# Output projection: third and fourth tile as one Strassen unit, with the sums of the merged rows in place and x loaded behind it

## The edit

Tiles 2 and 3 become one more unit of 7 products (`X_O`), by the code of the input projection. VectorE makes the four sums of quarters of the merged rows in place in `ma`, ScalarE and VectorE split them into `o_hi` and `o_lo`, and GpSimd makes the sums and low parts of the weights. The four sums share three places (`o_hi[4]` is `o_hi[3]`) that lie where `h_res` lies, so x is loaded when the sixth product is done. The weights of tiles 4 to 7 are split when the last operand is made from `ma`.

```diff
+X_O, S_O = XU, S_WO + 4
+O_LO = {3: 5, 2: 6, 5: 7, 4: 9}
@@ gpsimd
-            for n in range(S_AOUT, S_WOB):
+            for n in range(S_AOUT, S_O):
...
+            for n in range(3):
+                unit_sum(X_O, n)
+            for k in range(4):
+                unit_low(X_O, k)
+            pool.sem_inc(w_hi, RAW)
+            pool.sem_inc(w_split, RAW)
+            unit_sum(X_O, 3)
+            for k in range(4, STEPS):
+                unit_low(X_O, k)
             pool.wait_ge(mg_hi, KT)
             pool.wait_ge(mg_lo, KT)
+            pool.wait_ge(xs_hi, 9)
+            pool.wait_ge(xs_lo, 9)
             for j in range(8):
                 n = S_WOB + j
-                split(j % RAW, n, std_loads(n), E_WOB - 3, wo_h[:, j, :], wo_l[:, j, :])
+                split(j % RAW, n, std_loads(n), None, wo_h[:, j, :], wo_l[:, j, :])
@@ tensor
-            group8(G_WO + 2, S_WO + 4, MG)
-            group8(G_WO + 3, S_WO + 6, MG)
+            for k in range(STEPS):
+                unit_product(X_O, k)
@@ scalar
-            act.wait_ge(mm, done(S_WO - 1))
+            act.preload_act_table_set("natural_log_exp_and_others")
+            wo_out(0)
+            o_high(3)
+            o_high(2)
+            o_high(5)
+            unit_high(X_O, 0)
+            unit_high(X_O, 1)
+            wo_out(1)
+            unit_high(X_O, 2)
+            o_copy(0, 0, a)
+            unit_high(X_O, 3)
+            unit_high(X_O, 4)
+            o_copy(2, 2, a)
+            o_high(4, slice(0, 2))
+            o_high(4, slice(2, 4))
+            unit_high(X_O, 5)
+            o_copy(3, 3, c)
+            unit_high(X_O, 6)
+            act.wait_ge(xw_pm, x_done(X_O, 5))
             act.dma_start(h_res[:], xT).then_inc(xa_ld, 16)
+            o_copy(1, 6, a)
...
+            for u in range(2):
+                o_square(u)
@@ vector
             dve.memset(gbuf[:, 3, :], 0.0).then_inc(wo_sum, 1)
...
+            F11, F12, F21, F22 = (ma[:, KHALVES[h], HALVES[t]] for h in range(2) for t in range(2))
+            dve.wait_ge(mg_hi, KT)
+            dve.wait_ge(mg_lo, KT)
+            dve.tensor_tensor(F11, F12, F11, ALU.subtract).then_inc(xs_sum, 1)
+            dve.wait_ge(xs_sum, 9)
+            dve.tensor_tensor(F12, F22, F12, ALU.subtract).then_inc(xs_sum, 1)
+            dve.wait_ge(xs_sum, 10)
+            dve.tensor_tensor(F22, F22, F11, ALU.subtract).then_inc(xs_sum, 1)
+            dve.wait_ge(xs_sum, 11)
+            dve.tensor_tensor(F21, F21, F22, ALU.subtract).then_inc(xs_sum, 1)
+            wo_add(0)
+            o_low(3)
+            o_low(2)
+            o_low(5)
+            wo_add(1)
+            a, b, c = XBANKS[X_O]
+            o_add(0, 1, b, "e1")
+            dve.wait_ge(xw_pm, x_done(X_O, 2))
+            o_low(4, slice(0, 2))
+            o_low(4, slice(2, 4))
+            o_add(3, 4, a, "e3")
+            o_add(2, 5, c, "e4")
+            wo_add(2)
+            wo_add(3)
```

More of the change, by code:

```diff
@@ L82 @@
 G_WO, S_WO = 29, 36
-G_WOB, S_WOB = 33, 44
+G_WOB, S_WOB = 32, 44
+X_O, S_O = XU, S_WO + 4
 G_FFN, S_FFN = 39, 52
@@ L174, in build @@
         sgm, _ = place("sgm", [P, 8, HT], F32, a_Y)
+        o_hi = {i: place(f"o_hi{i}", [P, QK, HT], F32R, at_)[0]
+                for i, at_ in ((2, a_C1), (3, a_C1 + 16 * T), (5, a_D + 16 * T))}
+        o_lo = {i: place(f"o_lo{i}", [P, QK, HT], F32R, at_)[0]
+                for i, at_ in ((2, a_C1 + 8 * T), (3, a_C1 + 24 * T), (5, a_D + 24 * T))}
+        o_hi[4], o_lo[4] = o_hi[3], o_lo[3]
         silu, _ = place("silu", [P, T], F32, a_Q)
@@ L465, in x_loads @@
         def x_loads(v):
-            return 16 * (U_SLOTS // RAW + v)
+            return 16 * (U_SLOTS // RAW + v) if v < XU else std_loads(S_O)
         XBANKS = [(2, 1, 0)]
-        while len(XBANKS) < XU:
+        while len(XBANKS) < XU + 1:
             a_, b_, c_ = XBANKS[-1]
@@ L513, in x_row @@
         def x_row(v, r):
+            if v == X_O:
+                return mix[:, 2 + r // 2, HALVES[r % 2]]
             return x_rows(v, r, 1).rearrange("p a n -> p (a n)")
@@ L525, in x_operand, with o_operand @@
             return (xn_h, xn_l)[part][:, QK * kh + kk, at_:at_ + HC]
+        def o_operand(i, part, kk, s):
+            if i in o_hi:
+                return (o_hi, o_lo)[part][i][:, kk, s * HC:(s + 1) * HC]
+            kh, th = {0: (0, 0), 1: (1, 0), 6: (1, 1)}[i]
+            at_ = th * HT + s * HC
+            return (mg_h, mg_l)[part][:, QK * kh + kk, at_:at_ + HC]
         def gate_stored(e, v):
@@ L672, in std_weights @@
                 for n in range(a, b):
+                    if n == S_O + RAW:
+                        sp.wait_ge(xw_op, 4 * X_O + 3)
+                        sp.wait_ge(xw_lo, STEPS * X_O + 1)
+                    elif n == S_O + RAW + 1:
+                        sp.wait_ge(xw_op, 4 * X_O + 4)
+                        sp.wait_ge(xw_lo, STEPS * X_O + 3)
+                    elif n == S_O + RAW + 3:
+                        sp.wait_ge(xw_lo, STEPS * X_O + 6)
                     sp.wait_ge(w_split, n - RAW + 1)
@@ L969, in _ @@
                     product_add(PRODUCT_ADD[n])
+            for n in range(3):
[7 more added lines that the diff above has]
+                unit_low(X_O, k)
             pool.wait_ge(mg_hi, KT)
             pool.wait_ge(mg_lo, KT)
+            pool.wait_ge(xs_hi, 9)
+            pool.wait_ge(xs_lo, 9)
             for j in range(8):
                 n = S_WOB + j
-                split(j % RAW, n, std_loads(n), E_WOB - 3, wo_h[:, j, :], wo_l[:, j, :])
+                split(j % RAW, n, std_loads(n), None, wo_h[:, j, :], wo_l[:, j, :])
+            pool.wait_ge(xw_pm, x_done(X_O, 6))
             for j in range(HL):
@@ L1219, in unit_bank @@
                     taken(pe, G_U + 4 + k)
+                elif v == X_O and k < 2:
+                    taken(pe, G_WO + k)
                 elif k == 0:
@@ L1225, in unit_bank @@
                     x_evicted(pe, v, "e1")
-                elif k == 3 and v:
+                elif k == 3 and 0 < v < XU:
                     x_evicted(pe, v - 1, "e2")
@@ L1246, in unit_product @@
                     pe.wait_ge(xs_lo, OPERAND_AT[i])
+                if v == X_O and 2 <= i <= 5:
+                    pe.wait_ge(xs_lo, O_LO[i])
                 unit_bank(v, k)
@@ L1251, in unit_product @@
                             out = pe.matmul(ps[:, 2 * n + s, 0:HC], XRINGS[q % RING][wa][:, kk * P:(kk + 1) * P],
-                                            x_operand(i, xb, kk, s),
+                                            (o_operand if v == X_O else x_operand)(i, xb, kk, s),
                                             start=(i < 3 and kk == 0 and m == 0), stop=(kk == QK - 1 and m == 2),
@@ L1386, in _ @@
             group8(G_WO + 1, S_WO + 2, MG)
-            group8(G_WO + 2, S_WO + 4, MG)
-            group8(G_WO + 3, S_WO + 6, MG)
+            for k in range(STEPS):
+                unit_product(X_O, k)
+            pe.sem_inc(mm, RAW)
+            pe.sem_inc(ps_free[(G_WO + 2) % 2], 1)
             def mix_stat(c):
@@ L1404, in _ @@
                     free_set(pe, g)
+                    if c == 0:
+                        x_evicted(pe, X_O, ("e5", "e7")[half])
                     for m in range(2):
@@ L1654, in unit_high @@
             def unit_high(v, k):
-                if v >= XU:
-                    return
                 q = STEPS * v + k
@@ L1660, in unit_high @@
                     act.wait_ge(mm, done(U_SLOTS - HL + q // 2))
+                elif v == X_O and k in (0, 2):
+                    act.wait_ge(mm, done(S_O - HL + k // 2))
                 elif q >= RING:
@@ L1897, in unit_out @@
                 unit_turn(v, 3)
-                unit_high(v + 1, 0)
+                if v + 1 < XU:
+                    unit_high(v + 1, 0)
                 unit_turn(v, 4)
-                unit_high(v + 1, 1)
+                if v + 1 < XU:
+                    unit_high(v + 1, 1)
                 unit_turn(v, 5)
@@ L1907, in unit_out @@
                 unit_turn(v, 6)
-                unit_high(v + 1, 2)
+                if v + 1 < XU:
+                    unit_high(v + 1, 2)
             unit_high(0, 0)
@@ L1952, in _ @@
                 act.activation(mg_h[:, m, :], ma[:, m, :], ACT.Copy).then_inc(mg_hi, 1)
-            act.wait_ge(mm, done(S_WO - 1))
-            act.dma_start(h_res[:], xT).then_inc(xa_ld, 16)
[L1957 to L1966, removed]
+            act.preload_act_table_set("natural_log_exp_and_others")
@@ new lines, in o_high @@
+            def o_high(i, ks=slice(0, QK)):
[3 more added lines that the diff above has]
+            def wo_out(u):
+                g = G_WO + u
+                act.wait_ge(mm, done(S_WO + 2 * u + 1))
+                act.wait_ge(wo_sum, 1)
+                act.activation(t3(gbuf[:, 1 + u, :]), pset(g), ACT.Square).then_inc(wo_sq, 1)
+                act.activation(t3(mix[:, u, :]), pset(g), ACT.Copy,
```

(38 more changed lines are left out.)

## The program it belongs to

```python
merged = sigmoid(gate_a) * a_out + sigmoid(gate_b) * b_out
m = merged @ w_o                         # 1024 x 1024
h = x + rms_norm(m, n_mix_post)
f = square(relu(rms_norm(h, n_ffn_pre) @ w_up)) @ w_down
out = h + rms_norm(f, n_ffn_post)
```

## Baseline

| what | value |
|---|---|
| median of 3 runs | 1490.85 us |
| profiled execution, its own time | 1489.76 us |
| span of the profiled execution | 1487.9 us |
| TensorE busy | 1468.9 us (99%) |
| VectorE / ScalarE / GpSimd busy | 1015.3 / 642.1 / 839.2 us |
| share of TensorE in the chain that ended last | 97% |
| first matmul of tile 0, last of tile 3 to first of tile 4 | 726.6, about 772.1 us |

### Its profile

How to read it: one execution, slowest core, us unless ns; L and a number is a source line. 1 busy time by engine, 2 the same in 40 slices (tenths; PEclk the granted TensorE clock), 3 DMA queues, 4 the chain that set the end, 5 groups by cost and what they waited for, 6 DMA issues and landing times.

```text
span 1487.9 us, 28397 instructions
## 1 busy us (share of the span) xinstructions
PE 1468.9 (99%) x11360; PEld 1450.5 (97%) x11360; DVE 1015.3 (68%) x1264; ACT 642.1 (43%) x939; POOL 839.2 (56%) x572
## 2 busy tenths in 40 slices
PE   8999999999999999999999999999999999999996
PEld 5999999999999999999999999999999999999996
DVE  7999989967545725576715976666656766564856
ACT  6533444346444641130223956556656332332333
POOL 3477776787546652358475454555555655554556
PEclk9999999999999999999999999999999999999998
DMA  6013333321355357621421144566759575454634
GB/s 218 22 44 100 108 114 115 138 71 56 127 191 175 100 203 274 228 66 48 163 67 48 41 152 158 200 243 223 253 195 330 199 281 195 142 208 157 228 107 171
DMA packets 110093, 229.16 MB, mean 154 GB/s; under 512 B 8960, under 2 KB 20992, under 8 KB 108304
## 3 DMA queue, kind: packets, MB, share of 16 engines
q1 hardware_dynamic: 95296, 204.30, 39.5%
q10 hardware_dynamic: 14672, 23.09, 4.5%
HBM read 154.41 MB, written 72.95 MB: 153 GB/s over the span
## 4 chain that ended last, share of the span: by engine, by line
PE 97%; POOL 1%; ACT 0%; DVE 0%; issue 0%; DMA 0%; POOLq 0%; SPq 0%; DVEq 0%
PE ps L1499 40%; PE ps L1251 28%; PE ps L1037 15%; PE ps L1425 3%; PE ps L1412 3%; PE ps L1085 2%; PE ps L1178 1%; PE ps L1183 1%; PE ps L1194 1%; PE ps L1180 1%; POOL fac L1020 1%; PE ps L1161 0%; PE ps L1166 0%; PE ps L1208 0%; POOL fac L1022 0%
## 5 line engine op out<-in xcount | busy, mean ns | idle before, releaser
L1499 PE MATMUL ps<-tx_l,w_h 128*128 128x258 f32 x960 | 271.3, 283 | 0.0
L1499 PE MATMUL ps<-tx_h,w_h 128*128 128x258 f32 x960 | 271.3, 283 | 0.0
L1499 PE MATMUL ps<-tx_h,w_l 128*128 128x258 f32 x960 | 271.1, 282 | 0.0
L1007 POOL TENSOR_TENSOR w_l<-raw,w_h 128x512 fp32r<-128x512 f32 x120 | 184.2, 1539 | 147.3 <-ACT w_h L2066 146.9
L1499 PE MATMUL ps<-fx_l,w_h 128*128 128x258 f32 x720 | 203.7, 283 | 0.0
L1499 PE MATMUL ps<-fx_h,w_h 128*128 128x258 f32 x720 | 203.4, 282 | 0.0
L1499 PE MATMUL ps<-fx_h,w_l 128*128 128x258 f32 x720 | 203.4, 282 | 0.0
L1499 PEld LDWEIGHTS ps<-tx_h,w_h 128*128 128x128 f32 x960 | 181.4, 189 | 0.0
L1499 PEld LDWEIGHTS ps<-tx_l,w_h 128*128 128x128 f32 x960 | 181.4, 189 | 0.0
L1499 PEld LDWEIGHTS ps<-tx_h,w_l 128*128 128x128 f32 x960 | 181.2, 189 | 0.0
L2066 ACT ACTIVATE w_h<-raw 128x512 fp32r<-128x512 f32 x120 | 75.7, 631 | 185.6 <-PE ps L1499 177.5
(11 more groups left out here) (406 smaller groups left out, 4323.4 us busy)
## 6 DMA issues: line engine op xcount, KB each, us to landing
raw<-wseq_dram SPq DMA_DIRECT2D x260, 256.0 KB, 3.1
quad_scratch<-quad_h SPq DMA_DIRECT2D x16, 774.0 KB, 3.6
tx_h<-quad_scratch SPq DMA_DIRECT2D x12, 1032.0 KB, 10.7
tx_l<-hidden_scratch SPq DMA_DIRECT2D x12, 1032.0 KB, 12.9
gate_scratch<-gst SPq DMA_DIRECT2D x10, 1032.0 KB, 5.2
hidden_scratch<-hq_g SPq DMA_DIRECT2D x8, 1032.0 KB, 6.9
hidden_scratch<-stg_b SPq DMA_DIRECT2D x6, 1032.0 KB, 6.9
hq_g<-hidden_scratch SPq DMA_DIRECT2D x6, 1032.0 KB, 13.3
```

Source lines behind the costliest of these rows:

```text
L1007: pool.tensor_tensor(lo, src, hi.bitcast(F32), ALU.subtract).then_inc(q_lo, 1)
L1499: out = pe.matmul(ps[:, 2 * n + s, 0:HC], RINGS[q % RING][wa][:, kk * P:(kk + 1) * P], OPS[x][xb][:, QK * kh + kk, at_:at_ + HC], start=(i ...
```

## Measured

The edit cost 1.1% of the run time.

The kernel after takes 1506.34 us, the median of 5 runs (1505.73 to 1507.53), beside 1490.85 us before (5 runs, 1489.81 to 1491.51): the ratio is 1.0106, with an interval of 1.0091 to 1.0121. The change costs 15.5 us.

A forecast was written before the change was run, and what follows sets the result against it. The prediction took TensorE, busy without a gap from 726 to 823 us, to bound the kernel. Its sum was 1490.85 - 2.5 + 3.1 + 0.8 = about 1492.2 us; it predicted 1492.0 us, range 1489.3 to 1495.5.

The forecast's parts named there:

- no difference as the likeliest case: Whole kernel: time within 0.2% of before, chance 0.65; faster by over 0.2% 0.08, slower by over 0.2% 0.27.
- TensorE's saving: Tiles 2 and 3: four half groups of 22.74 us become a unit of 20.2 us, at most 2.5 us less.
- The stall ahead of the first product: Unit's start: product due at about 749.4 us starts near 752.5 after VectorE, ScalarE, GpSimd chain; TensorE stands about 3.1 us.
- The splits of tiles 4 to 7: Behind the unit: GpSimd's splits start at about 767.5 us, not 763.4, and end near 787; some 0.8 us lost.
- The x load: Behind the unit: the later load of x has time until 800 us; no loss entered in the sum.
- The prediction's strongest case for a slowdown: VectorE and GpSimd hold each other up, x delays tiles 4 to 7's weights: stalls 4 and 3 us, 1495.5 us; slower 0.27.

## Looking back

### Why the prediction was wrong

The prediction was 1492.0 us, with a range of 1489.3 to 1495.5 and no difference as the likeliest case; measured were 1506.34 us against 1490.85, slower by 15.5 us.

**The main cause.** The kernel is slower since TensorE waits for weights that GpSimd prepares too late. VectorE's new sums and low parts (each two SBUF inputs of 2064 elements) and GpSimd's weight sums and low parts hold each other up, so that GpSimd's 1.3 us operations take mostly 3.3 us, TensorE waits 6.22 us for the unit's first weight, and it runs on at 1.2 GHz for a while. With VectorE's operations cut to 8 of 516 columns (a kernel for timing only, as its output is not the block's), GpSimd's took 1.3 us, the wait and the slow clock behind it were gone, the stretch from tile 0 to tile 4 fell by 8.0 us, and the kernel was 5.1 us over before in place of 15.5. The second cause is the load of x, which delayed the first of the four weight slots issued beside it by some 10 us. With x loaded later alone the kernel was 11.7 us over before. With both causes lifted it was 1.6 us over.

**TensorE's saving: right.** Two groups of 72 matmuls over 344 tokens, 22.74 us together, against a unit of 20.2 were to give 2.5 us. With the weights in time the stretch from tile 0 to tile 4 took 42.84 us and not 45.46, 2.6 us less.

**The stall ahead of the first product: the step that failed first.** It was put at 3.1 us, by a chain of VectorE's third sum, three high parts on ScalarE, the weight's high part (at 751) and then 1.5 us of GpSimd. ScalarE was not the one to wait for: it had that high part ready at 750.56 us, which is 21.9 us behind the first matmul of tile 0. The prediction had put it at 24.4, and the product was due at 22.7. The error was that GpSimd was taken to be free for the low part and as quick as alone. It had three weight sums ahead of the low part in its own order, all beside wide VectorE operations, came to the low part at 754.41 and took 3.32 us. With ScalarE's weight parts put first, the high part was ready almost 8 us before GpSimd came to the low part, and the wait stayed at 6.22 us. Whether the first low part ahead of the three sums would have been soon enough was not tried. The contention was allowed for in VectorE's sums (3.4 us at most) and forgotten in the other engine of the pair.

**What a wait costs: left out.** The same stretch took 50.82 us after the change and 42.84 with the wait gone, so the wait of 6.22 us cost 7.98; in three more kernels with the same wait it cost 8.3 to 9.0. What comes on top, 1.8 to 2.8 us, is the restart and the granted clock, here 0.50 in the 3 us around the restart and 0.77 in the next 2. It changed with how long the clock stayed low behind the restart. The Trainium skill ("TensorE: Matmul & The Clock Gate", part on the HAM clock gate) has the same two levels, 1.2 GHz after idling and 2.4 GHz when busy; that the slow stretch comes on top of the wait, the trace shows. Waits of 0.2 to 1.7 us left the clock at 1.00.

**The splits of tiles 4 to 7: right in kind, too small.** That GpSimd starts to split their weights later than before was put at 0.8 us. With x out of the way it cost 2.1 us in five short waits, as GpSimd needs about 2.4 us for a slot that TensorE uses up in 1.9.

**The x load: put at nothing, since it "has time until 800 us".** That is so, and beside the point: what counts is what it holds up. A weight slot is loaded four splits before GpSimd wants it. Before the change the same load of 13.3 us ran where GpSimd waited 3.2 us for TensorE before each slot: a slot took 9.0 us to land beside it, and was wanted only 20.2 us after its issue (735.09 to 755.32). Now the load runs where four splits are over in 9.1 us (776.93 to 786.04) and a slot takes 13.1 to land: GpSimd waited 4.07 us for it and TensorE 4.38 us for GpSimd, with the clock at 0.50 again afterwards. With x loaded some 12 us later (counted from the first matmul of tile 0), the waits in these tiles fell from 5.2 to 2.1 us and the stretch from 56.63 to 51.68 us. How the two loads share the DMA engines, the queues show: while both had work, from 780 to 788 us, 100 packets of x (33 KB each) and 98 of weights (2 KB each) went. For each of the 16 engines a slot has 9 packets and x has 9, so one for one the slot ends only when x does; x landed 13.1 us after its issue, the slot too. The Trainium skill ("DMA: Bandwidth & Descriptors", section "Queues, rings and completion order") says that an engine goes round its queues a packet at a time; the equal counts agree.

**A third wait was not seen at all.** With the unit in place of two groups, tiles 4 to 7 took group numbers one lower, and with them the other set of PSUM banks. So the first FFN group wants the banks of the group just finished, and TensorE waits 1.71 us for ScalarE to empty them. With the last two halves exchanged, the same 1.71 us moved to the group where the same set now met itself, and the time stayed (1506.07 us). With both causes above lifted and the sets exchanged for all of these tiles the kernel fell by 1.65 us more, from 1492.61 to 1490.96, even with before (ratio 0.9997).

**The prediction's strongest case for a slowdown** named both true causes (the two engines holding each other up, and x delaying weights), and sized them at 4 and 3 us. They were 8.0 us from tile 0 to tile 4, and in tiles 4 to 7 5.2 us of waits, late splits included, and the slow clock behind them. The range ended 10.8 us too low.

What stays open: of the 10.4 us won with the narrow operations, about 8 are the first wait and its clock, and they are GpSimd's 3.3 us beside 1.3, since nothing else was outstanding there. The rest lies behind the first product, where the operands of the later products also came sooner, and no run parts the two. That the two engines take turns by whole instructions is read from their durations alone.

### What to carry to other kernels

Where work moves to VectorE while GpSimd is on the path to TensorE, cost both engines as one, as they were here: add their durations in that stretch, and follow GpSimd's own order up to the operation that TensorE waits for. A transfer with time to spare still has to be placed by what else is being loaded beside it, and how far ahead of its use that is loaded. A saving of 2.5 us on an engine that is 99% busy is gone at the first wait, and a wait of 4 to 6 us is to be entered with the slow clock that follows; renumbering groups calls for a look at which neighbours now share banks.

### What the runs showed of the hardware that was not expected

- VectorE (2.24 us alone) and GpSimd (1.1 to 1.3 us alone) each take 3.0 to 3.4 us for most operations when both stream from SBUF, for some 20 us on end.
- A 256 KB load took some 13 us beside a 4.1 MB load from another queue, where the kernel's median is 3.1 us; the two queues sent packets one for one, 98 of 2 KB and 100 of 33 KB in 8 us.
- After waits of 6.2 and 4.4 us, and of 3.2 us in the kernel with VectorE's part narrow, TensorE's granted clock was 0.50 in the stretches behind them; after waits up to 1.7 us it stayed at 1.00. The same wait of 6.22 us cost 8.0, 8.3, 8.7 and 9.0 us in four kernels.
